# Order of the first loads and norms in a macaron attention block on eight cores

## The diff under test

x of block 1 is loaded right behind x of block 0, without waiting for a modulation tile. `norm_early` squares, sums and scales by the inverse root for both blocks, before shift and scale are known; block 1's result lies in the place of x of block 4 until `norm_late` applies scale and shift. The first loads go round a longer ring (11 buffers). x of block 2 waits for modulation tile 7 instead of input-weight tile 1. The first group's output weights are asked for once x of block 2 is there, modulation tiles 8 to 11 once x of block 3 is there, and their products come after the group's units. The later modulation tiles start at unit 21 instead of 15. Helper names: `load` issues a weight load, `der` derives a row of scales from the modulation.

```diff
--- before.py
+++ after.py
@@ -425,7 +425,7 @@
     KT = view(o_kt, BF16, (3, 4, TB))
     V = view(o_v, BF16, (12, 8, 65))
     ACTB = view(o_kt, BF16, (4, 5, TB))
-    XS0 = view(o_kt, F32, (8, TB))
+    XSE = [view(o_kt, F32, (8, TB)), XB[:, 3, :, :]]
     SA = [view(o_kt + 20480 + 1024 * i, BF16, (TB,)) for i in range(3)]
     o_qt = alloc(8192)
     o_expb = alloc(8 * TABW * 2)
@@ -450,7 +450,8 @@
     TMPS = [[view(o + 2048 * i, F32, (TB,)) for i in range(2)] for o in (o_qt, o_expb)]
     MIXED = view(o_h, BF16, (4, 1024))
 
-    rings = {"f": [o_qt + 4096, o_att, o_att + 4096] + [o_w + 4096 * i for i in range(6)],
+    rings = {"s": [o_qt + 4096, o_att, o_att + 4096] + [o_w + 4096 * i for i in range(6)] + [o_expb, o_expb + 4096],
+             "f": [o_qt + 4096, o_att, o_att + 4096] + [o_w + 4096 * i for i in range(6)],
              "g": [o_qt, o_qt + 4096, o_expb + 4096, o_att, o_att + 4096] + [o_w + 4096 * i for i in range(6)],
              "m": [o_w + 4096 * i for i in range(6)], "u": [o_wx]}
     rpos = {k: 0 for k in rings}
@@ -514,6 +515,8 @@
     S.op("sp", lambda e: e.dma_start(out=CST, in_=cst_d), writes=[CST], dma="d_cst", nbytes=90112)
     S.op("sp", lambda e: e.dma_start(out=HALO, in_=x_d[0].rearrange("p (k t) -> p k t", k=8)), writes=[HALO], dma="d_x0",
          nbytes=1 << 21)
+    S.op("sp", lambda e: e.dma_start(out=XB[:, 0, :, :], in_=x_d[1].rearrange("p (k t) -> p k t", k=8)),
+         writes=[XB[:, 0, :, :]], dma="d_x1", nbytes=1 << 21)
     S.op("dve", lambda e: e.memset(ONES, 1.0 / 1024.0), writes=[ONES])
     S.op("dve", lambda e: e.memset(BONES, 0.0), writes=[BONES])
     S.op("dve", lambda e: e.memset(BONES[0:64, 0:64], 1.0 / 64.0), writes=[BONES])
@@ -525,7 +528,7 @@
     ADA = {}
 
     def ada_load(c, deps=()):
-        ADA[c] = load("f", ada_d[c], deps=deps)
+        ADA[c] = load("s" if c < 12 else "f", ada_d[c], deps=deps)
 
     def ada_mm(c, tile, first):
         wt = ADA[c][0].rearrange("p (k n) -> p k n", k=8)
@@ -595,36 +598,34 @@
             else:
                 ts(hk(b, kt), tb, DER[:, 3 * sub + 1, kt:kt + 1], ALU.add, [tb, DER[:, 3 * sub + 1, :]], [hk(b, kt)], 0.49)
 
-    def norm_apply0(rs):
+    def norm_early(b):
+        rs = norm_stats(b)
         for hf in range(2):
-            xs = XS0[:, 4 * hf:4 * hf + 4, :]
-            xh = HALO[:, 4 * hf:4 * hf + 4, :]
+            xs = XSE[b][:, 4 * hf:4 * hf + 4, :]
+            xh = xblk(b)[:, 4 * hf:4 * hf + 4, :]
             rb = bass.AP(rs.tensor, rs.offset, [list(rs.ap[0]), [0, 4], [1, TB]])
             tt(xs, xh, rb, ALU.mult, [xh, rs], [xs], 2.2)
 
-    def norm_apply1():
+    def norm_late(b):
         for kt in range(8):
-            xs = XS0[:, kt, :]
+            xs = XSE[b][:, kt, :]
             sc, sh = DER[:, 0, kt:kt + 1], DER[:, 1, kt:kt + 1]
             if kt % 3 == 1:
-                S.op("act", lambda e, kt=kt, xs=xs, sc=sc, sh=sh: e.activation(out=hk(0, kt), in_=xs, func=AF.Identity,
+                S.op("act", lambda e, kt=kt, xs=xs, sc=sc, sh=sh: e.activation(out=hk(b, kt), in_=xs, func=AF.Identity,
                                                                               bias=sh, scale=sc),
-                     reads=[xs, DER[:, 0:2, :]], writes=[hk(0, kt)], cost=0.72)
+                     reads=[xs, DER[:, 0:2, :]], writes=[hk(b, kt)], cost=0.8)
             else:
                 S.op("dve", lambda e, kt=kt, xs=xs, sc=sc, sh=sh: e.tensor_scalar(
-                    out=hk(0, kt), in0=xs, scalar1=sc, scalar2=sh, op0=ALU.mult, op1=ALU.add),
-                    reads=[xs, DER[:, 0:2, :]], writes=[hk(0, kt)], cost=0.49)
+                    out=hk(b, kt), in0=xs, scalar1=sc, scalar2=sh, op0=ALU.mult, op1=ALU.add),
+                    reads=[xs, DER[:, 0:2, :]], writes=[hk(b, kt)], cost=0.49)
 
     def norm(b, sub):
         norm_apply(b, sub, norm_stats(b))
 
     for c in range(8):
         ada_load(c)
-    rs0 = norm_stats(0)
-    norm_apply0(rs0)
-    xloads = []
-    S.op("sp", lambda e: e.dma_start(out=XB[:, 0, :, :], in_=x_d[1].rearrange("p (k t) -> p k t", k=8)),
-         writes=[XB[:, 0, :, :]], dma="d_x1", nbytes=1 << 21, deps=[ADA[6][1]])
+    norm_early(0)
+    norm_early(1)
     t_ada = Tile()
     for c in range(8):
         ada_mm(c, t_ada, 0)
@@ -638,8 +639,7 @@
     GSTART = [sum(GSIZES[:g]) for g in range(len(GSIZES))]
 
     def ffn(wi_d, wo_dd, sub, blocks, first):
-        ring = "f" if first else "g"
-        ada_next = [8] if first else [36]
+        ada_next = [12] if first else [36]
         ucount = [0]
         uops = []
 
@@ -669,15 +669,13 @@
             tt(ACTB[:, jl, b, :], sa, lambda: pst(tb), ALU.mult, [sa, tb], [ACTB[:, jl, b, :]], 0.69)
             uops.append(S.ops[-1])
             n = ucount[0]
-            if ada_next[0] < 36 and n >= 9 and (ada_next[0] < 12 or n % 3 == 0):
+            if ada_next[0] < 36 and n > 20 and n % 3 == 0:
                 c = ada_next[0]
                 ada_load(c, [uops[max(0, n - 7)]])
                 t = Tile()
                 ada_mm(c, t, c)
                 ada_out(t, c, 1)
                 ada_next[0] += 1
-                if ada_next[0] == 12:
-                    der(2)
                 if ada_next[0] == 36:
                     for r in range(3, 9):
                         der(r)
@@ -699,17 +697,19 @@
                     [t, DER[:, 3 * sub + 2, :], xk(b, n)], [xk(b, n)], 0.75)
 
         wo_pos = 0
+        xl = {}
         ng = len(GSIZES)
         for g in range(ng):
             nk = GSIZES[g]
+            ring = "g" if not first else ("s" if g == 0 else "f")
             bmajor = g == 0 or g == ng - 1
             lastg = g == ng - 1
 
-            def wo_load():
+            def wo_load(deps=()):
                 r = []
                 for q in range((nk + 1) // 2):
                     full = 2 * q + 1 < nk
-                    r.append(load(ring, wo_dd[wo_pos + q], None if full else 1)[0])
+                    r.append(load(ring, wo_dd[wo_pos + q], None if full else 1, deps)[0])
                 return r
             if bmajor:
                 wl = [load(ring, wi_d[GSTART[g] + jl]) for jl in range(nk)]
@@ -717,16 +717,18 @@
                 if lastg:
                     wos = wo_load()
                 if first and g == 0:
-                    for b, after in ((2, wl[1][1]), (3, wl[3][1]), (4, wl[3][1])):
-                        S.op("sp", lambda e, b=b: e.dma_start(out=XB[:, b - 1, :, :],
+                    norm_late(0)
+                    norm_late(1)
+                    for b, after in ((2, ADA[7][1]), (3, wl[3][1]), (4, wl[3][1])):
+                        xl[b] = S.op("sp", lambda e, b=b: e.dma_start(out=XB[:, b - 1, :, :],
                                                               in_=x_d[b].rearrange("p (k t) -> p k t", k=8)),
                              writes=[XB[:, b - 1, :, :]], dma="d_x%d" % b, nbytes=1 << 21, deps=[after])
+                    wos = wo_load([xl[2]])
+                    for c in range(8, 12):
+                        ada_load(c, [xl[3]])
                 for i, b in enumerate(blocks):
                     if g == 0 and first:
-                        if i == 0:
-                            norm_apply1()
-                            norm(blocks[1], 0)
-                        elif i + 1 < len(blocks):
+                        if 0 < i < len(blocks) - 1:
                             norm(blocks[i + 1], 0)
                     for jl in range(nk):
                         unit(jl, b, wts[jl])
@@ -746,7 +748,14 @@
                                      reads=[XB[:, b - 1, n:n + 4, :]], dma="d_st", nbytes=1 << 20,
                                      deps=[RELOAD[b]] if b in RELOAD else ())
                 if not lastg:
-                    wos = wo_load()
+                    if first:
+                        for c in range(8, 12):
+                            t = Tile()
+                            ada_mm(c, t, c)
+                            ada_out(t, c, 1)
+                        der(2)
+                    else:
+                        wos = wo_load()
                     for b in blocks:
                         outp(b, nk, wos)
             else:
```

## The computation

```python
# x (2, 8192, 1024), c (2, 1024); one layer
cc = silu(c)
mod = (cc @ w_ada + b_ada).reshape(b, 9, 1024)        # (shift, scale, gate) x 3
h = rms_norm(x, g_ffn1) * (1 + sc1) + sh1
a, g = split(h @ w_ffn1_in)                           # 1024 -> 2 x 2816
x = x + 0.5 * gt1 * ((silu(a) * g) @ w_ffn1_out)
h = rms_norm(x, g_mix) * (1 + sc2) + sh2
x = x + gt2 * token_mix(h, ...)                       # banded attention, pooling, two gates
h = rms_norm(x, g_ffn2) * (1 + sc3) + sh3
x = x + 0.5 * gt3 * swiglu(h, w_ffn2_in, w_ffn2_out)
```

## The kernel as it stood

| | us |
|---|---|
| time, median of 3 | 1582.96 (1581.0 to 1584.09) |
| profiled execution, its own time | 1581.47 |
| its span (slowest core; cores 1572.1 to 1579.6) | 1579.6 |
| TensorE busy | 1494.0 (95%) |
| VectorE busy | 809.4 (51%) |
| ScalarE busy | 454.8 (29%) |
| chain of waits: TensorE, DMA | 88%, 6% of the span |

### One profiled run, no edit

One profiled execution on the slowest core, in us unless ns is written; L12 is line 12 of the kernel. 1 busy time (PEld: TensorE's weight loads), 2 busy tenths in 40 slices (PEclk: granted clock), 3 DMA queues, 4 the chain that ended last, 5 costly groups with the idle time before them and its releaser, 6 DMA issues.

```text
span 1579.6 us, 23368 instructions; the slowest of 8 cores (1572.1 to 1579.6 us)
## 1 busy us (share of the span) xinstructions
PE 1494.0 (95%) x8372; PEld 707.3 (45%) x8372; DVE 809.4 (51%) x1315; ACT 454.8 (29%) x641; POOL 78.4 (5%) x152
## 2 busy tenths in 40 slices
PE   1597999999999999988999999999999999999998
PEld 1243444444444444454565444444444444444443
DVE  1353717245163556667875557745544616253644
ACT  2462010110101026548666444523511010101010
POOL 1001000000000000000000000001000000000000
PEclk7799999999999999999999999999999999999999
DMA  9946142531624201340024445336332131211022
GB/s 176 249 84 94 29 71 47 88 67 28 107 54 74 41 14 67 76 103 1 15 68 73 76 68 121 68 64 116 54 54 40 28 54 28 47 27 28 1 107 107
DMA packets 24302, 107.12 MB, mean 68 GB/s; under 512 B 2816, under 2 KB 3072, under 8 KB 21760
## 3 DMA queue, kind: packets, MB, share of 16 engines
q0 software_dynamic: 21312, 75.67, 28.7%
q1 hardware_dynamic: 2880, 29.98, 5.4%
HBM read 168.71 MB, written 12.58 MB: 115 GB/s over the span
## 4 chain that ended last, share of the span: by engine, by line
PE 88%; DMA 6%; DVE 2%; ACT 2%; issue 2%; POOL 0%; DVEq 0%; ACTq 0%; POOLq 0%
PE ps L663 42%; PE ps L693 21%; PE ps L1007 7%; PE ps L817 4%; PE ps L1020 3%; PE ps L1039 3%; DMA arena<-w1i 2%; PE ps L953 1%; DMA arena<-w_kqvu 1%; PE ps L800 1%; PE ps L577 1%; DMA arena<-w_ada 1%; DVE arena L496 1%; PE ps L899 1%; PE ps L863 1%
## 5 line engine op out<-in xcount | busy, mean ns | idle before, releaser
L663 PE MATMUL ps<-arena 128*128 128x512 bf16 x3152 | 690.7, 380 | 7.8 <-DMA arena<-w1i 4.9
L484 ACT ACTIVATE arena<-ps 128x512 bf16<-128x512 f32 (+3 forms) x426 | 268.0, 653 | 967.1 <-PE ps L663 800.7
L663 PEld LDWEIGHTS ps<-arena 128*128 128x128 bf16 x3152 | 306.7, 98 | 376.9 <-issue 12.1
L496 DVE SCALAR_TENSOR_TENSOR arena<-ps,arena 128x512 f32<-128x512 f32 (+1 forms) x500 | 359.5, 747 | 79.0 <-PE ps L693 20.4
L490 DVE TENSOR_TENSOR arena<-arena,ps 128x512 bf16<-128x512 bf16 x198 | 134.7, 686 | 501.0 <-PE ps L663 482.4
L693 PE MATMUL ps<-arena 128*128 128x512 bf16 x1584 | 346.7, 380 | 5.9 <-DMA arena<-w1o 3.8
L693 PEld LDWEIGHTS ps<-arena 128*128 128x128 bf16 x1584 | 155.1, 98 | 194.1 <-issue 11.9
L490 DVE TENSOR_TENSOR arena<-arena 128x1024 bf16<-128x1024 bf16 (+8 forms) x178 | 109.9, 637 | 33.6 <-ACT arena L484 27.6
L1007 PE MATMUL ps<-arena 128*128 128x512 bf16 x512 | 116.0, 379 | 0.0
L496 DVE SCALAR_TENSOR_TENSOR arena<-arena 128x512 f32<-128x512 f32 (+1 forms) x120 | 84.4, 739 | 31.5 <-ACT arena L484 22.2
L484 ACT ACTIVATE arena<-arena 128x512 f32<-128x512 f32 (+2 forms) x86 | 89.5, 1053 | 35.7 <-DVE arena L496 22.8
(11 more groups left out here) (60 smaller groups left out, 495.5 us busy)
## 6 DMA issues: line engine op xcount, KB each, us to landing
arena<-w_ada POOLq DMA_DIRECT2D x36, 512.0 KB, 8.9
arena<-w_gate POOLq DMA_DIRECT2D x24, 512.0 KB, 7.3
arena<-w1i POOLq DMA_DIRECT2D x22, 512.0 KB, 7.1
arena<-w3i POOLq DMA_DIRECT2D x22, 512.0 KB, 5.2
arena<-x SPq DMA_DIRECT2D x5, 2048.0 KB, 14.1
outT<-arena SPq DMA_DIRECT2D x8, 1024.0 KB, 3.9
arena<-w1o POOLq DMA_DIRECT2D x10, 512.0 KB, 6.7
arena<-w_kqvu POOLq DMA_DIRECT2D x10, 512.0 KB, 7.9
```

What stands on the lines that cost most here:

```text
L484: return e.activation(out=o, in_=i, func=func, scale=scale)
L496: return e.scalar_tensor_tensor(out=out, in0=in0() if callable(in0) else in0, scalar=scalar, in1=in1() if callable(in1) else in1, op0=op0, ...
L663: ins = e.matmul(pst(t), lhsT=w[:, kt, :], rhs=hk(b, kt), start=(kt == 0), stop=(kt == 7))
```

## Expected

Transfers, not TensorE, were taken to bind where the change acts, with the DMA engines full. 14 + 8 + 1.5 = 23 us, less 2, gave 1562 us, range 1555 to 1571.

## Timing with the edit

The kernel now needs 0.75% less time.

| | before | changed |
|---|---|---|
| time, median of 5 | 1582.48 us (1581.0 to 1584.09) | 1571.03 us |
| ratio, 95% interval | | 0.9925 [0.9911, 0.994] |
| spans of the eight cores, median and slowest | 1574.4, 1579.6 us | 1564.0, 1570.4 us |
| end of the first group's output projection, median of the cores | 188.0 us | 175.5 us |
| from there to the end of the span, median | 1386.4 us | 1389.2 us |

A forecast was written before the change was run, and what follows sets the result against it.

The forecast's parts named there:

- block 1 starting early: First group: block 1's norm is ready when block 0 ends, its 64 matmuls start at 67 instead of 80.86; 14 us.
- the weights being there at the end of the group: First group's end: output and gate weights already loaded, so the wait from 144.90 to 153.58 before the output projection goes; 8 us.
- slow matmuls behind that pause: Output projection: slow first matmuls after the wait for weights (23 in 6.69 us, against 64 in 14.39) speed up; some 1.5 us.
- less 2 us: Taken off the sum for block 2's norm and for later loads that now wait for the output weights' buffers; 2 us.
- its x came late: Kernel before: block 1 starts only at 80.86 because its x came late and its norm is made only then.
- the norm of block 2: Block 2's x lands near 60 us with use at 81; part of the 2 us taken off.
- The modulation weights: First loads: 2 MB of x moved to the front takes about 7 us, so modulation weights are complete near 45 us.
- The fourth input-weight tile: Block 0's four input-weight tiles share the engines with x of block 2; these six megabytes end near 63 us.

## Review

### Why the prediction was right in direction and nearly twice too large in size

The prediction said: 14 us from block 1 starting early, 8 us from the weights being there at the end of the group, 1.5 us of slow matmuls behind that pause, less 2 us; 21 us in all. The kernel became 11.5 us faster (11.9 by the ratio, 0.9925), to 1571.03 us, the very end of the range of 1555 to 1571.

- **Main cause of the gain: the early output and gate weights.** With them alone, x and norms left as before, the kernel was 9.3 us faster (0.9941), against 9.5 forecast for this term; the early x and norms on top of them brought nothing that can be told from the noise (0.9925 against 0.9941; the intervals overlap). That 9.3 meets 9.5 so closely is in part luck. The pause is gone in every kernel that has these weights early, and the projection runs at full speed, as forecast (34.69 us instead of 36.26). But the units of blocks 2 to 4 also became some 4.5 us shorter (43.3 instead of 47.8 us on the slowest cores), since no modulation products stand between them, and this the prediction did not have. At the end of the first group the early weights are worth more than 9.5 (188.0 to 173.7 us), and the later groups take 2.8 us longer in the median (1386.4 to 1389.2). In the six kernels that begin with the later modulation tiles at unit 21 instead of 15 this rest is 1387.3 to 1389.7 us, in the two others 1386.4 and 1385.8; the cores of one execution differ by 5 us. That two modulation products moved from the first group into the later ones, one behind a wait of up to 1.4 us for its weights, fits that; it was not tried by itself.
- **The failed step: "block 1's norm is ready, and its 64 matmuls start at 67 instead of 80.86: 14 us off the path".** The first half of the claim is right: block 1 starts near 67.5 us on the core whose rows it used, and at 67 to 71 over the eight cores. But an earlier start counts only if the next block is ready too. With the early x and norms alone the kernel gained 6.9 us (0.9956), half of the 14. Two things eat into the rest. Block 0 ends 2 to 3 us later than before, because x of block 2 now runs beside the input weights: with x of block 2 asked for later again block 0 ended some 4 us earlier and the first group 2.7 us earlier (in the whole time this did not show beyond the noise). And block 2's norm is not ready at the end of block 1: its logarithm stands in ScalarE's fixed order behind Silus of block 1 and a square of block 3, and TensorE waits 3.28 us for it even when all transfers are in time. The prediction's reason for the late block 1, that its x came late, is also only half of it: in the kernel before that x had landed at 50.3 us on core 7, 17 us before block 0 ended, while its squares began at 57.33 and its statistics ran at 64.85 and 67.44, behind TensorE's wait for the fourth input-weight tile. Whether the early load or the early norm brings the gain was not tried apart.
- **Why the two parts together gave less than their sum: they collide.** 9.3 and 6.9 make 16.2, the changed kernel has 11.5 by the medians, 11.9 by its ratio. The early output weights are asked for just ahead of x of block 3 and run beside it (16.3 us to landing on the slowest core, against 8.0 without them), ScalarE waits 6.82 us for it with ready work behind, and TensorE, for want of a free PSUM bank, stands still for 3.88 us and then works at a low clock. With the weights asked for behind x of block 4, and not one instruction in another order on ScalarE or TensorE, the kernel was 16.4 us faster than before (0.9896): 4.5 us come back. The intervals of the two ratios just touch; x of block 3 landed 7.7 to 10.7 us after it was asked for on the eight cores, instead of 12.4 to 16.3. The prediction took off 2 us for "the norm of block 2" and later loads, and did not follow the transfer of block 3 at all.
- **A theory that fell:** that only the order on ScalarE is to blame. With the squares of blocks 3 and 4 put later, block 2 started at 83 to 86 us instead of 92 to 100, and the ratio to the kernel before was 0.9917, within the noise of 0.9925; kept from filling the gaps with other work, it was 0.9968. In that order each later norm begins too late and TensorE waits 3.95 us before block 3 and before block 4. The late transfer is a cause that can be removed without loss, the order is not, at least not in this way.
- **The modulation weights** were forecast complete near 45 us; their last product runs at 46.4 us on the slowest core, 44.4 to 45.7 on the others. The fourth input-weight tile, forecast near 63, landed at 62.7 to 64.8. Those terms were right.

So the difference between the forecast (21.5 us before rounding) and the 11.9 of the ratio is made up as follows. The start of block 1, less the 2 us taken off, was forecast at 12 and brought 6.9 alone: 5.1 too much. The early weights were forecast at 9.5 and brought 9.3 alone: 0.2. The collision of the two costs 4.3 to 4.5. Within the 5.1, about 2.7 is the late block 0 by the trace; the wait of 3.3 us for block 2's norm was largely covered by the 2 us taken off. The 2.8 us of the longer rest are not a further item, since the 9.3 has them in it.

### What to carry to other kernels

Moving a block's start forward is worth only as much as the next blocks' inputs can follow: go through the transfers and the norm of each following block before writing down the whole gap. Two changes that each ask for transfers earlier need not add up while the DMA engines are full; let those that are needed last go last, behind the ones that something already waits for. On an engine that works in order, look at what stands behind an instruction that waits for a transfer, since that is what the lateness costs.

### What the runs showed that was not expected

The same work order gave 0.9925 or 0.9896 by nothing but the moment at which 6 MB of reads (two output-weight tiles and four modulation tiles of 1 MB) are let go. The cores differ in it: x of block 3 let ScalarE go on at 75.3 us on core 0 and at 81.2 on core 1 of one execution, and their spans are 1558.5 and 1570.4 us. And a pause of TensorE can cost more than itself. Behind that of 3.88 us on core 1 the stretch from 85 to 90 us has a granted clock of 0.53, close to the lower of its two levels (1.2 of 2.4 GHz), and 32 matmuls took 9.99 us where 7.07 is the time of 32 at full clock. But behind a pause of 3.14 us on core 4 of the same execution the clock stayed full and the 32 took 7.07, while behind one of 2.78 us on core 7 they took 8.75. The stretch on core 1 and the matmuls on core 4:

```profile
85.00:90.00 5.00, 5.00 (x14) 1.85 (x13) 0.00 (x0) 2.55 (x4) 0.00 (x0) 0.53 1.01 180
```

```profile
79.20 7.07 PE L663 MATMUL ps<-arena 128*128 128x512 bf16 x32 [3.14 <-ACT arena L485]
```
